# Layer-norm statistics about a pivot taken during the last panels, in a two-layer diffusion step

## The diff under test

Gone are the eight centrings, the squares and the sixteen products over them behind the last panel. Behind the fourth panel TensorE takes the mean of the first four tiles, and doubles it, as the pivot. VectorE subtracts the pivot from every tile while panels 5 to 8 run, ScalarE squares, and VectorE adds the squares. Behind the last panel one product gives the mean about the pivot, and one the mean square. The variance is their difference; Sqrt on ScalarE and a reciprocal on VectorE, with a Newton step, give the inverse root. Every tile is centred once more just before it is scaled. The norm's shift is folded into the modulation's beforehand, so that XM and XH come straight from YT, on VectorE and ScalarE. Part of the state-space preparation in the first norm is split into pieces that stand at other places.

```diff
         def pe_stage(pe, name, moving_h, moving_l, kt=KT, ready=None, count=0, paced=False):
 
             base = BASE[name]
             held = max(kt - 2, 0)
+            normed = base + COUNT[name] in norm_after
...
+                    if normed and u == 2:
+                        pe.wait_ge(ln_pivot, norm_after.index(base + 8) + 1)
                     split_panel(base + SLOTS * (i + 1) + u)
                     for k in range(kt):
                         ins = tile(u, k)
+                        if normed and u == 1 and k == 1:
+                            pe_pivot(pe, norm_after.index(base + 8))
                     ins.then_inc(pe_done, 1)
...
+        def pe_pivot(pe, q):
+            pe.wait_ge(ln_sum, 2 * q + 1)
+            for h in range(2):
+                ins = nc.tensor.matmul(PS[:, 4 + h, 0:HALF], MEANW[:, :], ACC[:, HALF * h:HALF * h + HALF],
+                                       start=True, stop=True)
+            ins.then_inc(ln_mean, 1)
+
         def pe_norm(pe, q):
-            pe.wait_ge(ln_sum, q + 1)
+            if q == 0:
+                pe.wait_ge(ssm_a, 7)
+            pe.wait_ge(ln_sum, 2 * q + 2)
             for h in range(2):
                 ins = nc.tensor.matmul(PS[:, h, 0:HALF], MEANW[:, :], ACC[:, HALF * h:HALF * h + HALF],
                                        start=True, stop=True)
             ins.then_inc(ln_mean, 1)
-            for k in range(KT):
-                pe.wait_ge(ln_sq, KT * q + k + 1)
-                for h in range(2):
-                    ins = nc.tensor.matmul(PS[:, 2 + h, 0:HALF], MEANW[:, :], SQ[:, k % 2, HALF * h:HALF * h + HALF],
-                                           start=(k == 0), stop=(k == KT - 1))
-                ins.then_inc(ln_sqsum, 1)
+            pe.wait_ge(ln_sqsum, 7 * q + 7)
+            for h in range(2):
+                ins = nc.tensor.matmul(PS[:, 2 + h, 0:HALF], MEANW[:, :], squares(q)[:, 2, HALF * h:HALF * h + HALF],
+                                       start=True, stop=True)
+            ins.then_inc(ln_ms, 1)
+
+        def squares(q):
+            return SQB if q else SQA
...
+        def act_split_norm(name, q):
+            a = nc.scalar
+            base = BASE[name]
+            more = base + COUNT[name] < PANELS
+
+            def split(u):
+                if more:
+                    split_hi(base + SLOTS + u + SLOTS, u, ada=ada_before(name))
+
+            def square(k):
+                if k < 5:
+                    a.wait_ge(ln_cent, KT * q + k + 1)
+                else:
+                    a.wait_ge(psum_free, base + k + 1)
+                if k >= 3:
+                    a.wait_ge(ln_sqsum, 7 * q + k - 2)
+                a.activation(squares(q)[:, k % 2 if k else 2, :], X[:, k, :], ACT.Square).then_inc(ln_sq, 1)
+
+            for u in range(SLOTS):
+                split_hi(base + u + SLOTS, u, ada=ada_before(name))
+            a.wait_ge(memset_done, 3)
+            a.activation(ONE[:, 1:2], ONE[:, 0:1], ACT.Sqrt)
+            if q == 0:
+                a.wait_ge(kv_out, 32)
+            split(0)
+            for k in range(3):
+                square(k)
+            split(1)
+            for k in range(3, 5):
+                square(k)
+            split(2)
+            square(5)
+            if q == 0:
+                act_ssm_start(0)
+            square(6)
+            if q == 0:
+                act_ssm_start(1)
+            split(3)
+            square(7)
...
+        def dve_residual_norm(name, layer, gate, q):
+            base = BASE[name]
+            v = nc.vector
+            more = base + COUNT[name] < PANELS
+
+            def residual(k):
+                v.wait_ge(pe_done, base + k + 1)
+                col = MODS[:, layer, gate * KT + k, :]
+                for s, b, cols, where in stream_parts(layer == 1):
+                    if layer == 0:
+                        src, dst = PS[:, 2 * (k % SLOTS) + b, cols], X[:, k, where]
+                    else:
+                        src = PS[:, 2 * (k % SLOTS) + b, 0:HALF].rearrange("p (t c) -> p t c", c=NCHUNK)[:, :, cols]
+                        dst = X[:, k, HALF * b:HALF * b + HALF].rearrange("p (t c) -> p t c", c=NCHUNK)[:, :, cols]
+                    ins = v.scalar_tensor_tensor(out=dst, in0=src, scalar=col[:, s:s + 1], in1=dst, op0=ALU.mult, op1=ALU.add)
+                ins.then_inc(psum_free, 1)
+
+            def add_to_sum(k):
+                v.wait_ge(psum_free, base + k + 1)
+                return v.tensor_tensor(ACC[:, :], ACC[:, :], X[:, k, :], ALU.add)
+
+            def center(k):
+                v.wait_ge(psum_free, base + min(k, 4) + 1)
+                v.tensor_tensor(X[:, k, :], X[:, k, :], PIVOT[:, :], ALU.subtract).then_inc(ln_cent, 1)
+
+            def add_square(k):
+                v.wait_ge(ln_sq, KT * q + k + 1)
+                v.wait_ge(ln_sqsum, 7 * q + k - 1) if 7 * q + k > 1 else None
+                total = squares(q)[:, 2, :]
+                v.tensor_tensor(total, total, squares(q)[:, k % 2, :], ALU.add).then_inc(ln_sqsum, 1)
+
+            def split(u):
+                if more:
+                    split_lo(base + SLOTS + u + SLOTS, u)
+
+            for k in range(SLOTS):
+                residual(k)
+                if k == 1:
+                    v.wait_ge(psum_free, base + 1)
+                    v_link(v.tensor_copy(ACC[:, :], X[:, 0, :]))
+                if k > 1:
+                    v_link(add_to_sum(k - 1))
+                if k == 3:
+                    add_to_sum(3).then_inc(ln_sum, 1)
+                split_lo(base + k + SLOTS, k)
+            residual(4)
+            split(0)
+            v.wait_ge(ln_mean, 2 * q + 1)
+            v.tensor_scalar(by_half(PIVOT[:, :]), halves(4), 2.0, None, ALU.mult).then_inc(ln_pivot, 1)
+            v.wait_ge(ln_pivot, q + 1)
+            v_link(v.scalar_tensor_tensor(out=ACC[:, :], in0=PIVOT[:, :], scalar=-4.0, in1=ACC[:, :], op0=ALU.mult, op1=ALU.add))
+            for k in range(6):
+                center(k)
+            v.wait_ge(ln_cent, KT * q + 6)
+            residual(5)
+            v_link(add_to_sum(4))
+            v_link(add_to_sum(5))
+            split(1)
+            center(6)
+            add_square(1)
+            add_square(2)
+            v.wait_ge(ln_cent, KT * q + 7)
+            residual(6)
+            v_link(add_to_sum(6))
+            split(2)
+            center(7)
+            add_square(3)
+            add_square(4)
+            add_square(5)
+            v.wait_ge(ln_cent, KT * q + 8)
+            residual(7)
+            add_to_sum(7).then_inc(ln_sum, 1)
+            add_square(6)
+            add_square(7)
+            split(3)
...
+                if part and sixth % 3 == 1:
+                    shift = MODS[:, layer, (sixth - 1) * KT:sixth * KT, :]
+                    b = PV2[:, KT * (part - 1):KT * part].unsqueeze(2).to_broadcast([P, KT, 2])
+                    v_link(v.tensor_tensor(FOLD[:, :, :], cols, b, ALU.mult))
+                    v_link(v.tensor_tensor(shift, shift, FOLD[:, :, :], ALU.add))
...
         def dve_norm(q):
             v = nc.vector
-            v.wait_ge(ln_mean, q + 1)
-            for k in range(KT):
-                v.tensor_tensor(by_half(X[:, k, :]), by_half(X[:, k, :]), halves(0), ALU.subtract).then_inc(ln_cent, 1)
-            v.wait_ge(ln_std, 2 * q + 2)
-
-            v_link(v.tensor_tensor(RT[:, :], RSTD[:, :], RSTD[:, :], ALU.mult))
-            v_link(v.scalar_tensor_tensor(out=by_half(RT[:, :]), in0=halves(2), scalar=LN_EPS / ALPHA ** 2,
-                                          in1=by_half(RT[:, :]), op0=ALU.add, op1=ALU.mult))
-            v_link(v.tensor_scalar(RT[:, :], RT[:, :], -0.5, 1.5, ALU.mult, ALU.add))
-            v_link(v.tensor_tensor(RSTD[:, :], RSTD[:, :], RT[:, :], ALU.mult))
+            v.wait_ge(ln_ms, q + 1)
+            v.wait_ge(ln_msq, q + 1)
+            v.scalar_tensor_tensor(out=by_half(RT[:, :]), in0=halves(2), scalar=LN_EPS / ALPHA ** 2,
+                                   in1=by_half(STD[:, :]), op0=ALU.add, op1=ALU.subtract).then_inc(ln_var, 1)
+            v.wait_ge(ln_m, q + 1)
+            for k in range(2):
+                dve_norm_center(q, k)
+            v.wait_ge(ln_std, q + 1)
+            v_link(v.reciprocal(RSTD[:, :], STD[:, :]))
+            v_link(v.tensor_tensor(RT[:, :], RT[:, :], RSTD[:, :], ALU.mult))
+            v_link(v.tensor_tensor(RT[:, :], RT[:, :], RSTD[:, :], ALU.mult))
+            v_link(v.scalar_tensor_tensor(out=RSTD[:, :], in0=RT[:, :], scalar=3.0, in1=RSTD[:, :], op0=ALU.subtract, op1=ALU.mult))
+
+        def dve_norm_center(q, k):
+            nc.vector.tensor_tensor(X[:, k, :], X[:, k, :], ACC[:, :], ALU.subtract).then_inc(ln_off, 1)
 
         def dve_norm_scale(q, k):
 
             v = nc.vector
             if k >= 2:
                 v.wait_ge(ln_x, KT * q + k - 1)
-            v.wait_ge(ln_cent, KT * q + k + 1)
+            v.wait_ge(ln_off, KT * q + k + 1)
```

(148 more changed lines are left out.)

9 lines of the change are left out of this document (1 added, 8 removed).

## The program it belongs to

```python
def layer_norm(x, g, b):
    xf = x.astype(jnp.float32)
    mu = jnp.mean(xf, -1, keepdims=True)
    var = jnp.mean(jnp.square(xf - mu), -1, keepdims=True)
    return ((xf - mu) * lax.rsqrt(var + LN_EPS) * g + b).astype(x.dtype)

def modulate(x, shift, scale):
    return x * (1 + scale) + shift

def trunk_layer(x, mods, mixer, ln_g, ln_b, w1, w3, w2):
    sh1, sc1, g1, sh2, sc2, g2 = mods
    out, extra = mixer(modulate(x, sh1, sc1))
    x = layer_norm(DN_ALPHA * x + g1 * out, ln_g[0], ln_b[0])
    x = layer_norm(DN_ALPHA * x + g2 * swiglu(modulate(x, sh2, sc2), w1, w3, w2), ln_g[1], ln_b[1])
    return x, extra
```

## The kernel as it stood

| | |
|---|---|
| median of three runs | 1960.53 us |
| the profiled execution | 1959.53 us, span 1957.6 us |
| PE busy | 1731.7 us (88%) |
| DVE busy | 900.3 us (46%) |
| ACT busy | 583.5 us (30%) |
| mean granted TensorE clock | 0.928 of full speed |
| chain that ended last | PE 75%, DMA 10%, DVE 5%, ACT 3% |
| WL split (L430), 188 of them | 1.33 us each |
| MATMUL on XH, WH (L458) | 0.31 us each |

### Its profile

The page is one execution under the profiler, slowest core; times in us unless marked ns, Lnnn a source line. Parts: engine busy times, 40 slices in busy tenths (PEclk is TensorE's granted clock), DMA queues, the critical chain, the costliest instruction groups (busy, mean ns, idle before and its releaser), DMA issues.

```text
span 1957.6 us, 29395 instructions
## 1 busy us (share of the span) xinstructions
PE 1731.7 (88%) x11648; PEld 1569.2 (80%) x11648; DVE 900.3 (46%) x1655; ACT 583.5 (30%) x893; POOL 223.4 (11%) x217
## 2 busy tenths in 40 slices
PE   5797997969999999999788648899979999999994
PEld 2694345959999999999688008899869999999992
DVE  0427675576652675355542980232553232232344
ACT  2215564153221331222513032322143212211214
POOL 0000122122441252130020120000000000000000
PEclk9897998979999999999795768999989999999996
DMA  7531663402442443343184567332203322231301
GB/s 254 98 97 47 209 217 93 99 22 69 138 119 77 135 137 103 98 119 96 54 199 124 181 189 160 82 105 65 82 5 86 86 76 76 65 86 48 88 17 54
DMA packets 272670, 203.29 MB, mean 104 GB/s; under 512 B 30584, under 2 KB 238576, under 8 KB 272560
## 3 DMA queue, kind: packets, MB, share of 16 engines
q1 hardware_dynamic: 238752, 162.19, 28.7%
q10 hardware_dynamic: 27312, 23.93, 4.4%
q0 software_dynamic: 6496, 15.61, 3.1%
HBM read 177.05 MB, written 24.64 MB: 103 GB/s over the span
## 4 chain that ended last, share of the span: by engine, by line
PE 75%; DMA 10%; DVE 5%; ACT 3%; POOL 2%; SPq 2%; issue 1%; ACTq 1%; DVEq 0%; POOLq 0%
PE PS L458 63%; DMA RAW<-in_w_ada 7%; PE PS L529 3%; PE PS L609 2%; PE PS L1452 2%; SPq L408 1%; PE PS L1473 1%; DVE WL L430 1%; DMA TOEP<-k_scratch 1%; PE PS L1349 1%; ACT X L820 1%; ACTq L1404 1%; DMA b_scratch<-BP 1%; PE PS L1471 1%; SPq L1439 0%
## 5 line engine op out<-in xcount | busy, mean ns | idle before, releaser
L458 PE MATMUL PS<-XH,WH 128*128 128x320 f32 x2112 | 487.2, 311 | 49.8 <-DVE XL L829 45.9
L458 PE MATMUL PS<-XL,WH 128*128 128x320 f32 x2112 | 484.4, 310 | 0.0
L458 PE MATMUL PS<-XH,WL 128*128 128x320 f32 x2112 | 483.6, 310 | 0.0
L458 PEld LDWEIGHTS PS<-XH,WH 128*128 128x128 f32 x2112 | 356.4, 190 | 51.7 <-issue 50.2
L425 ACT ACTIVATE WH<-RAW 128x1024 fp32r<-128x1024 f32 x188 | 198.5, 1058 | 601.3 <-PE PS L458 594.8
L458 PEld LDWEIGHTS PS<-XL,WH 128*128 128x128 f32 x2112 | 357.1, 190 | 0.0
L458 PEld LDWEIGHTS PS<-XH,WL 128*128 128x128 f32 x2112 | 356.6, 189 | 0.0
L430 DVE TENSOR_TENSOR WL<-RAW,WH 128x1024 fp32r<-128x1024 f32 x188 | 245.5, 1328 | 7.9 <-ACT WH L425 6.7
L648 DVE TENSOR_TENSOR HT<-PS,GT 128x640 f32<-128x640 f32 x52 | 42.8, 824 | 437.3 <-PE PS L458 432.9
L458 PE MATMUL PS<-HH,WH 128*128 128x320 f32 x832 | 189.2, 308 | 0.0
L458 PE MATMUL PS<-HL,WH 128*128 128x320 f32 x832 | 189.2, 307 | 0.0
(11 more groups left out here) (225 smaller groups left out, 1636.0 us busy)
## 6 DMA issues: line engine op xcount, KB each, us to landing
RAW<-in_ffn_w SPq DMA_DIRECT2D x120, 512.0 KB
RAW<-in_w_ada SPq DMA_DIRECT2D x96, 512.0 KB
c_scratch<-G ACTq DMA_DIRECT2D x32, 256.0 KB, 3.6
b_scratch<-BP ACTq DMA_DIRECT2D x16, 512.0 KB, 2.7
BT<-b_scratch POOLq DMA_DIRECT2D x8, 1024.0 KB, 5.4
RAW<-in_ssm_w_glu SPq DMA_DIRECT2D x16, 512.0 KB
CPL<-c_scratch SPq DMA_DIRECT2D x8, 1024.0 KB, 5.7
RAW<-in_ffn_w SPq DMA_DIRECT2D x16, 384.0 KB
```

Of the source, the lines that this page charges most:

```text
L458: ins = nc.tensor.matmul(PS[:, 2 * u + h, 0:HALF], w[:, u, k, :], m[:, k, HALF * h:HALF * h + HALF], start=start, stop=stop)
```

## Timing with the edit

The kernel now needs 1.2% less time.

The changed kernel takes 1934.51 us (median of four runs, 1932.91 to 1938.98) where the kernel before takes 1959.59. The ratio is 0.9884, with a 95% interval of 0.9867 to 0.9902: 1.2% faster, about 25 us. The profiled execution took 1933.95 us, its span is 1932.2 us and its mean granted clock 0.925.

The account below looks back on a forecast made before the run. TensorE, 88% busy, was taken to bound the kernel but wait at the norms. The four norms' savings, 27.6 us in sum, less 2 for pivot products and 1.5 for slowness beside GpSimd, gave 1936.5 us, range 1924 to 1950.

Parts of the forecast that it names:

- The path behind the last panel: First norm, last residual to next matrix product: 13.3 us without the reciprocal, an estimated 4.1 for it, 17.4 instead of 30.5.
- The first norm: Gap falls from 30.5 to 17.4 us, saving 13; 4.8 us idle per 7.9 us panel holds the moved work.
- the 1.5: First norm: 1.5 us taken off the saving for some VectorE slowness beside GpSimd.
- The second norm: Panels every 5.3 us with 2.15 idle: VectorE ends late, so only 1 us is saved.
- the 11: Second norm: VectorE, given the moved centring and squares, ends some 11 us late behind the panels.
- 12 us of moved work: Centring and squares moved ahead cost VectorE about 12 us during a norm's last four panels.
- The third and fourth norm: Third: about 1 us left over, saves 10. Fourth: VectorE 4 us late, output centring adds 2.6, saves 3.5.
- The pivot products: TensorE's products inside the panels cost about 1 us each, 2 in all where TensorE is the limit.
- The feed: Behind the norm VectorE makes a tile each 3.1 us, not 2.25; TensorE takes 3.5, so it stays hidden.
- The strongest way to a slower kernel: Tiles at 4.6 us fall behind TensorE: 24 lose some 26 us, about 1966 us with waits; slower overall: 0.04.

## Review

### Why the prediction was right, and where it was not

The forecast was 1936.5 us, and the kernel took 1934.5. The direction, the main cause and the sum were right; of the four norms' shares two were off, and the sum is close in part by luck.

**The main cause** is the overlap: centring, squares and their sum run under the last four panels. With them put back behind the last panel, everything else of the change kept, the kernel took 1979.2 us, 45 us above the changed one by the medians (38 us by the traces, from the first stage that the change touches) and 1% above the kernel before. A norm's stretch, from the first residual of its stage to the first result of the next, became 5.6, 3.4, 8.7 and 3.8 us shorter for the four norms; against a second profile of the kernel before it is 5.5, 2.1, 8.0 and 2.6.

**The path behind the last panel**, from the last residual to the next matrix product, was put at 13.3 us and an estimated 4.1 for the reciprocal, 17.4 together. The reciprocal measured 4.14 us. With GpSimd's work moved away the first gap measured 17.3 us; in the changed kernel the third is 18.5 and the second 19.7. This step was right within 1 to 2 us. In the second norm 3.3 us pass from the last addition of squares to the variance instead of about 2, the modulation takes 1.04 us instead of 0.80, and VectorE then waits 0.87 us for ScalarE's high part, which the sum leaves out.

**The first norm** was to save 13 us, less 1.5 for VectorE's slowness beside GpSimd. It saved 5.6. The term that was mis-sized is the 1.5: two additions of squares took 5.43 us where the second norm needs 1.75, the sum 1.98 against 0.82, a weight split 2.95 against 1.22, two centrings 2.98 against 1.55, 8 us in all. With GpSimd's six multiplications held back all of them were short. This was to be read beforehand: the kernel before shows the same multiplications from 398.3 to 412.5 us, and two sum additions that take 3.28 us there against 1.67 in the second norm. The new work was put just there. The kernel before, VectorE and the first of the multiplications on GpSimd, and last the centrings of its second norm, with no such work beside them:

```profile
397.70 3.28 DVE L694 TENSOR_TENSOR ACC<-ACC,X 128x640 f32<-128x640 f32 x2
400.91 2.95 DVE L430 TENSOR_TENSOR WL<-RAW,WH 128x1024 fp32r<-128x1024 f32 x1
403.78 5.92 DVE L780 TENSOR_TENSOR X<-X,PS 128x640 f32<-128x640 f32 x8
...
398.30 2.01 POOL L1252 TENSOR_TENSOR BW<-BB,AC 128x1024 f32<-128x1024 f32 x1 [42.10 <-ACT AC L1163]
...
930.60 5.93 DVE L780 TENSOR_TENSOR X<-X,PS 128x640 f32<-128x640 f32 x8 [0.40 <-PE PS L603]
```

The old centrings, which read the mean from PSUM, took their full-speed 5.92 us in the midst of GpSimd's work. The new centrings, and the additions of squares that TensorE did before, take both inputs from SBUF. So the change also moved work from a form that wasn't slowed to one that was.

The Trainium skill (SBUF — State Buffer, SBUF: two separate sides) says that VectorE and GpSimd share one pair of ports, held by one of them for a whole instruction, and that a VectorE instruction with two inputs from SBUF, or in a 2-port performance mode, contends for it. By that rule the trace agrees: the variance, which reads one input from PSUM, kept its 0.81 us in the midst of GpSimd's work.

**The second norm** was to save 1 us, since VectorE would end some 11 us late. It saved 3.4 (2.1 against the second profile). The step that failed is the 11: it doesn't follow from the prediction's own terms. 12 us of moved work, set against the idle time before the last three residuals of the kernel before (2.15 us twice, and 1.71 before the one at 915.78 us), leave 6 us; the changed kernel's VectorE ended 5.6 us late (panel done at 923.5, residual at 929.07). The longer path, 19.7 us for 17.4, took 2.3 us of that surplus back. The residual with the 1.71 us (VectorE timeline of the kernel before):

```profile
915.78 1.14 DVE L708 SCALAR_TENSOR_TENSOR X<-PS,MODS,X 128x128 f32<-128x128 f32 x3 [1.71 <-PE PS L458]
```

**The third and fourth norm** were put at 10 and 3.5 us and gave 8.7 and 3.8 (8.0 and 2.6 against the second profile).

**The pivot products** were put at about 1 us each, 2 in all, for the stages in which TensorE is the limit. Measured, the time from the first residual to the last panel's end grew by about 1.1 us in each of the four norms, over 4 us in all.

**The feed** was put at 3.1 us a tile against TensorE's 3.5. In the first norm it is 3.2 (low parts at 425.06 and 428.26), in the second 3.5 (955.62 and 959.14), with nothing to spare. In each norm TensorE waited for the first tile and for none behind it. The strongest way to a slower kernel, a feed that falls behind, didn't come.

**Not foreseen** were two stretches in which the change touches nothing or little: behind the first norm 2.5 us were lost, and the state-space stretch gave 5.7 (397.65 us in two profiles of the kernel before, 390.0 to 392.5 in six with the change). Their causes are open. The forecast wanted about 24 us from the norms, pivot products and GpSimd's share taken off; they gave 18 to 21.5, and the state-space stretch, which no term of the sum has, filled the rest. That the total came out within 2 us is luck in that part.

**The parts beside the overlap.** The new root was no gain: with Ln and Exp put back, the Ln table loaded early, the kernel took 1924.0 us, 10.5 less. The fused modulation was one: without it the kernel took 1944.5 us, 10 more, and the traces give it 8 us.

### What to carry to other kernels

Work that waits behind the last panel of a stage can go under the panels, if the engine that does it has idle time there: count its work against the spacing of the panels, stage by stage, since the same code had 1.3 us to spare at 7.9 us a panel, nothing at 7.0, and was 5.6 us late at 5.3. Before putting VectorE work anywhere, look what GpSimd does in that stretch and price the work by rows from beside it, and note which operands lie in PSUM: here eight subtractions that read PSUM weren't slowed. Whether leaving the mean in PSUM would have saved the new ones was not tried. Moving GpSimd's work away helps only if the next stretch can bear it, which here it couldn't. In a serial chain, price each step by its own form: one reciprocal of 640 columns (4.14 us) cost more than a table load and an exponential (1.28 and 0.74 us).

### What the runs showed of the hardware that was not expected

VectorE's slowdown beside GpSimd depends on the instruction. A copy of 128 columns, which took 0.23 us without GpSimd's multiplications beside it, took 2.04 us with them, and a split of 1024 columns 2.95 instead of 1.22; GpSimd's own multiplications took 1.93 to 3.23 us. The delay of one instruction lies between 1.2 us (the sum) and 1.8 us (the copy, and each of two additions of squares on average) here and doesn't shrink with the instruction, so short ones suffer most by ratio. The copy has a single input. Instructions with one input in PSUM weren't delayed: 0.81 us for the variance, 5.92 us for eight centrings in the kernel before.

Ln and Exp needed a table load each, 1.28 us, in the kernel before; in the variant that put them back with the Ln table loaded early, one load was left in each norm, between the two. The Trainium skill (ScalarE: Activation LUTs, Table sets: the hidden batching unit) counts one load for Ln followed by Exp, since one set has both. Here the measurement says otherwise: the load stands between the two in each norm, so this program didn't use that set.

Behind each norm TensorE, idle for 11 to 13 us before, began at 1.2 GHz (pairs of matmuls 0.53 us apart) and then rose to 2.4 GHz (0.29 us apart); how soon varied. In the first norm of the kernel before it stayed low from 427.15 to about 432.5 us, in the changed kernel only from 421.90 to about 424.8. That is why the first result of the next stage came 6.4 us earlier where the first product came 5.3 earlier. The shorter gap doesn't explain it: in the third norm, with the gap 10 us shorter, the low stretch was about 5.4 us in both kernels, and two profiles of the kernel before had 6.0 and 2.8 us in the second norm, 5.3 and 3.3 in the third. By the two spacings, 3.2 us less at the low clock are worth an estimated 1.4 us and 2.0 us less 0.9, which is about what those norms differ by between the two profiles (1.3 and 0.7 us).
